# Moving one of three expert-weight loads from SyncE's queue to ScalarE's queue

## The chip, the cores and the metric
The kernel runs on one core of one Trainium2 chip. The metric is the device time of one execution in microseconds (us). The kernel before takes 3116.14 us, the median of 3 runs (3113.87 to 3121.65).

## What is computed
The reference is a diffusion backbone of two layers (DEPTH 2). Each layer mixes 256 latent tokens (and, in the first layer, 256 context tokens as well) with three mixers, and then applies a mixture of experts. Only the experts matter here:

```
def expert_block(args):
    xe, e = args
    return (jax.nn.silu(xe @ w1[e]) * (xe @ w3[e])) @ w2[e]
```

There are 32 experts in a layer; each token goes to 2 of them. `w1` and `w3` are 1024x512 and `w2` is 512x1024, all in float32, so each of the three matrices of an expert has 2 MiB, and a layer reads all 96 of them.

## The kernel before, in words
`stage_moe(nc, K, l)` does the mixture of experts of layer `l`. A first block routes the tokens and sorts them by expert; a second block, the expert loop, is the one that the change touches; a third one weighs and adds the results.

In the expert loop, expert `e` uses the set `s = e % 2` of two sets of three SBUF buffers (`w1[s]`, `w3[s]`, `w2[s]`; `expert_tiles`, L2153). Five engines run side by side and meet at semaphores:

- SyncE (L2493 to L2526) issues the loads. `load_up(sp, e + 2, s, i)` (L2208, the transfer is at L2209) loads `w1` (i = 0) or `w3` (i = 1) of expert e + 2 into the set that expert e used; `load_down` (L2211, L2212) loads `w2`. `body(e, s)` waits, in this order, for `half_up` (TensorE is done with w1 of e), `up` (done with w3) and `down_done` (done with w2), and issues the load that follows from each. All loads go onto SyncE's one DMA queue and are served there in order.
- TensorE (L2537 to L2548) multiplies by w1 and by w3 (`raise_half`, L2219, 32 matmuls each; then `half_up` and `up` rise), turns the result of the expert before (`back`, L2241), waits for `gated`, turns the gated product (`turn_gated`, L2225), waits for `g_copied`, and multiplies by w2 (`lower`, L2235, 16 matmuls; then `down_done` rises). It waits for the landing of w1, w3 and w2 ahead of each (`up_in`, `w2_in`).
- ScalarE (L2583 to L2589) computes the tanh of the gate (L2585) after `half_up`, copies the turned gate out of PSUM (L2587) after `g_turned`, raising `g_copied`, and copies the result (L2589) after `down_done`.
- VectorE forms the gated product (L2625, L2629), takes the tokens of expert e + 2 (`take`, L2615) and stores the turned result (`store`, L2246).

A block of 64 slots holds an expert's tokens. What exceeds 64 is done between expert 15 and expert 16 (MID = 16), in up to `n_over` rounds (L2516, L2561, L2596, L2657), each in set 0, with their number `n` known at run time only; rounds that are not needed are skipped one by one. Around them each engine's loop is split into halves. SyncE's last loop of the first half ends with the loads of expert 15; after the rounds `body(MID - 2, 0, n + 1)` and `body(MID - 1, 1)` (L2522, L2523) load experts 16 and 17. In this input layer 0 has three such rounds and layer 1 none. Experts 0 and 1 are loaded ahead (in layer 0 w3 and w2 of expert 1 at the start of the loop, L2505 to L2507).

Of the kernel before, what the change touches and what calls it, by code (L numbers as in the profile page):

```python
# [24 lines left out]
N_EXP, N_GRP, D_EXP, TOP_K = 32, 4, 512, 2  # L25
# [2127 lines left out]
def expert_tiles(K, l, e, s):  # L2153

    up = lambda kib: K.f(kib, KC * D_EXP).rearrange("p (k f) -> p k f", k=KC)
    down = lambda kib: K.f(kib, 4 * D).rearrange("p (f d) -> p f d", f=4)
    places = (up(104 + 48 * s), up(120 + 48 * s), down(136 + 48 * s))
    return [(dst, K.A[w][l, bass.ds(e, 1)].rearrange("a p (k f) -> p (a k) f", k=k))
            for dst, w, k in zip(places, ("e_w1", "e_w3", "e_w2"), (KC, KC, 4))]


def stage_moe(nc, K, l):
# [24 lines left out]
    with stage(nc, *names) as (rooted, scaled, normed, h_split, slots_ready, rows_made, rows_copied, diags, w_ready, pt_ready, y_rounded, y_split, consts_in, logits, logits_copied, logits_turned, exped, routed, counted, h_turned,  # L2187
# [20 lines left out]
        def load_up(sp, e, s, i):  # L2208
            sp.dma_start(*expert_tiles(K, l, e, s)[i]).then_inc(up_in[s][i], 16)  # L2209

        def load_down(sp, e, s):  # L2211
            sp.dma_start(*expert_tiles(K, l, e, s)[2]).then_inc(w2_in[s], 16)  # L2212
# [15 lines left out]
        def gated_turned(s):  # L2228
            return K.ps[:, 4 * s, HF:2 * HF].rearrange("p (j h t) -> p j h t", j=2, h=2)
# [20 lines left out]
        with nc.Block() as block:  # L2250
# [28 lines left out]
            @block.sync  # L2279
            def _(sp):  # L2280
                K.early.hand_over(sp, 3, consts_in)
                K.early.hand_over(sp, 0, up_in[0][0])
                sp.sem_inc(up_in[0][1], 16)
                K.early.hand_over(sp, 1, w2_in0)
                for i in range(3 - ns):
                    load_up(sp, 1, 1, i)
                if ns == 1:
                    load_down(sp, 1, 1)
                clear_left(sp)
# [198 lines left out]
        with nc.Block() as block:  # L2488
            number = lambda eng: eng.value_load(ints[0:1, OVER_N:OVER_N + 1], min_val=0, max_val=n_over)

            MID = N_EXP // 2

            @block.sync  # L2493
            def _(sp):
                def body(e, s, freed=None):
                    for i, sem in enumerate((half_up, up, down_done)):
                        sp.wait_ge(sem, e + 1)
                        if freed is not None:
                            sp.wait_ge((o_half, o_up, o_down)[i], freed)
                        if i < 2:  # L2500
                            load_up(sp, e + 2, s, i)
                        else:
                            load_down(sp, e + 2, s)

                if ns == 2:  # L2505
                    load_up(sp, 1, 1, 1)
                    load_down(sp, 1, 1)  # L2507
                with sp.Fori(0, MID // 2 - 1) as i:
                    for s in range(2):
                        body(i * 2 + s, s)  # L2510
                n = number(sp)
                for sem in (half_up, up, down_done):
                    sp.wait_ge(sem, MID - 1)
                for sem in (o_half, o_up, o_down):
                    sp.sem_inc(sem, 1)
                with sp.Fori(0, n_over) as b:  # L2516
                    with sp.If(n > b):
                        e = sp.value_load(ints[0:1, bass.ds(b + OVER_E, 1)], min_val=0, max_val=N_EXP - 1)
                        for (dst, src), used, landed in zip(expert_tiles(K, l, e, 0), (o_half, o_up, o_down), (o_in1, o_in3, o_in2)):
                            sp.wait_ge(used, b + 1)  # L2520
                            sp.dma_start(dst, src).then_inc(landed, 16)
                body(MID - 2, 0, n + 1)  # L2522
                body(MID - 1, 1)  # L2523
                with sp.Fori(0, MID // 2 - 1) as i:
                    for s in range(2):
                        body(i * 2 + (MID + s), s)  # L2526
# [52 lines left out]
            @block.scalar  # L2579
            def _(act):  # L2580
                act.preload_act_table(ACT.Exp)

                def expert(e, s):  # L2583
                    act.wait_ge(half_up, e + 1)
                    act.activation(th[s], K.ps[:, 4 * s, 0:HF], ACT.Tanh, scale=0.5).then_inc(tanh_done, 1)  # L2585
                    act.wait_ge(g_turned, e + 1)
                    act.activation(gT[s], gated_turned(s), ACT.Copy).then_inc(g_copied, 1)  # L2587
                    act.wait_ge(down_done, e + 1)
                    act.activation(y[s], K.ps[:, 4 * s + 2, :], ACT.Copy).then_inc(y_out, 1)  # L2589

                with act.Fori(0, MID // 2) as i:
                    for s in range(2):
                        expert(i * 2 + s, s)
                n = number(act)
                act.wait_ge(y_back, MID)
                with act.Fori(0, n_over) as b:  # L2596
                    with act.If(n > b):
                        act.wait_ge(o_half, b + 2)
                        act.wait_ge(o_step, b + 1)
                        act.activation(th[0], K.ps[:, 0, 0:HF], ACT.Tanh, scale=0.5).then_inc(o_tanh, 1)  # L2600
                        act.wait_ge(o_turned, b + 1)
                        act.activation(gT[0], gated_turned(0), ACT.Copy).then_inc(o_copied, 1)
                        act.wait_ge(o_down, b + 2)
                        act.wait_ge(o_back, b + 1)
                        act.activation(y[0], K.ps[:, 2, :], ACT.Copy).then_inc(o_out, 1)
                act.wait_ge(o_back, n + 1)
                with act.Fori(0, MID // 2) as i:
                    for s in range(2):
                        expert(i * 2 + (MID + s), s)

            @block.vector
            def _(v):
# [179 lines left out]
def build(nc, A):  # L2792
# [3 lines left out]
    with ExitStack() as ctx:  # L2796
# [54 lines left out]
        for l in range(DEPTH):  # L2851
            stage_norm_filter(nc, K, l)
            stage_hyena(nc, K, l)
            stage_merge(nc, K, l, 2, first=True)
            stage_attention(nc, K, l)
            stage_merge(nc, K, l, 1, first=False)
            stage_mlstm(nc, K, l)
            stage_merge(nc, K, l, 0, first=False)
            stage_out(nc, K, l)
            stage_moe(nc, K, l)  # L2860
# [124 lines left out]
```

## Time and profile before

| what | us |
|---|---|
| median of 3 runs | 3116.14 (3113.87 to 3121.65) |
| the profiled execution: its time | 3118.74 |
| its span | 3116.9 |
| TensorE busy in it | 2704.1 (87%) |
| VectorE busy | 1391.7 (45%) |
| ScalarE busy | 922.3 (30%) |
| share of SyncE's DMA queue q1 in the time of the 16 DMA engines | 50.5% |

The profile shows one execution; times in it count from the span's start. The busy shares are means over stages with different limits. The expert loops run from about 1215 to 1731 us (layer 0) and from about 2628 to 3084 us (layer 1). In the rows, PE is TensorE, DVE VectorE, ACT ScalarE, SP or SPq SyncE with its queue; "x32" is the number of instructions that a line merges; in square brackets stands the idle time ahead of it and what ended it.

### The profile page before, as it was taken

What the parts mean: (1) busy time and instruction counts of PE and PEld (TensorE: products, weight loads), DVE (VectorE), ACT (ScalarE), POOL (GpSimd) and SP (SyncE); (2) the same over time, 40 slices, a digit from 0 to 9 for tenths busy, and PEclk for the clock granted to TensorE, in tenths of its full rate; (3) what the DMA queues carried; (4) which work ended last, traced back from release to release, by engine and by line L of the source; (5) the groups of instructions that cost most, each with busy time, mean ns of one, the idle gap of its engine ahead of it and who ended that gap; (6) DMA issues with size and microseconds to landing.
All of it is one profiled execution on the core that took longest, in us unless ns stands there. A gap on an engine that the chain in (4) does not pass through costs nothing. (4 is left out here: it accounts for less than half of the span.)

```text
span 3116.9 us, 40798 instructions
## 1 busy us (share of the span) xinstructions
PE 2704.1 (87%) x15599; PEld 1960.7 (63%) x15599; DVE 1391.7 (45%) x2540; ACT 922.3 (30%) x1596; POOL 0.2 (0%) x4
## 2 busy tenths in 40 slices
PE   6998999889998988887888888788789988987886
PEld 3887766567787766443444558766679886444444
DVE  6556655566555843111111666644474554111112
ACT  4223244433443231100000253344434453100001
POOL 0000000000000000000000000000000000000000
PEclk9999999999999998999899989999889999999999
DMA  6113411043211533999999312621162246999995
GB/s 251 56 66 134 153 41 54 14 182 111 79 68 55 202 144 163 428 429 386 413 429 429 125 62 88 239 82 54 53 230 95 68 145 268 429 428 428 428 429 213
DMA packets 59495, 635.11 MB, mean 204 GB/s; under 512 B 7855, under 2 KB 9841, under 8 KB 11377
## 3 DMA queue, kind: packets, MB, share of 16 engines
q1 hardware_dynamic: 59376, 633.55, 50.5%
q8 instruction: 72, 1.18, 0.2%
q14 instruction: 47, 0.38, 0.0%
HBM read 632.48 MB, written 1.05 MB: 203 GB/s over the span
## 5 line engine op out<-in xcount | busy, mean ns | idle before, releaser
L191 PE MATMUL ps<-rounded,rounded 128*128 128x256 f32 (+1 forms) x1856 | 639.6, 345 | 68.5 <-DVE rounded L182 38.0
L192 PE MATMUL ps<-rounded,rounded 128*128 128x256 f32 (+1 forms) x1856 | 629.0, 339 | 0.0
L193 PE MATMUL ps<-rounded,rounded 128*128 128x256 f32 (+1 forms) x1856 | 628.5, 339 | 0.0
L2219 PE MATMUL ps<-high_arena,low_arena 128*64 128x256 f32 x4288 | 499.0, 388 | 126.0 <-DMA high_arena<-in_e_w 95.5
L2219 PEld LDWEIGHTS ps<-high_arena,low_arena 128*64 128x64 f32 x4288 | 315.9, 139 | 330.6 <-DMA high_arena<-in_e_w 111.2
L182 DVE TENSOR_TENSOR rounded<-low_arena,rounded 128x1024 fp32r<-128x1024 f32 (+3 forms) x344 | 369.5, 1097 | 250.5 <-ACT rounded L178 245.9
L191 PEld LDWEIGHTS ps<-rounded,rounded 128*128 128x128 f32 x1856 | 360.3, 194 | 114.2 <-DVE rounded L182 40.1
L193 PEld LDWEIGHTS ps<-rounded,rounded 128*128 128x128 f32 x1856 | 360.2, 194 | 36.4
L192 PEld LDWEIGHTS ps<-rounded,rounded 128*128 128x128 f32 x1856 | 360.6, 194 | 35.6 <-issue 0.5
L178 ACT ACTIVATE rounded<-low_arena 128x1024 fp32r<-128x1024 f32 (+3 forms) x344 | 313.6, 950 | 198.6 <-PE ps L193 113.9
L167 PE MATMUL ps<-high_arena 128*128 128x256 f32 (+3 forms) x1072 | 262.2, 397 | 42.2 <-DVE high_arena L551 12.9
L2235 PE MATMUL ps<-high_arena,low_arena 128*64 128x512 f32 x1072 | 244.8, 598 | 31.7 <-ACT low_arena L2587 30.3
L167 PEld LDWEIGHTS ps<-high_arena 128*128 128x128 f32 x1072 | 194.3, 194 | 96.4 <-issue 31.0
L2625 DVE SCALAR_TENSOR_TENSOR low_arena<-low_arena,ps 128x256 f32<-128x256 f32 x64 | 27.0, 421 | 488.0 <-ACT low_arena L2585 488.0
L2235 PEld LDWEIGHTS ps<-high_arena,low_arena 128*64 128x64 f32 x1072 | 71.1, 136 | 162.4 <-issue 114.7
L1355 PE MATMUL ps<-rounded,rounded 128*128 128x512 f32 (+1 forms) x368 | 149.1, 405 | 4.2 <-ACT high_arena L1486 2.3
L1357 PE MATMUL ps<-rounded,rounded 128*128 128x512 f32 (+1 forms) x368 | 138.2, 376 | 0.0
L1356 PE MATMUL ps<-rounded,rounded 128*128 128x512 f32 (+1 forms) x368 | 137.8, 374 | 0.0
L2629 DVE SCALAR_TENSOR_TENSOR low_arena<-low_arena,ps 128x256 f32<-128x256 f32 x64 | 27.0, 421 | 226.5 <-PE ps L2219 226.5
L2587 ACT ACTIVATE low_arena<-ps 128x256 f32<-128x256 f32 x64 | 24.5, 383 | 319.2 <-PE ps L2225 319.2
L2589 ACT ACTIVATE low_arena<-ps 128x512 f32<-128x512 f32 x64 | 38.2, 597 | 240.3 <-PE ps L2235 240.3
L2585 ACT ACTIVATE low_arena<-ps 128x256 f32<-128x256 f32 x64 | 24.5, 383 | 264.7 <-PE ps L2219 264.7
(384 smaller groups left out, 2737.6 us busy)
## 6 DMA issues: line engine op xcount, KB each, us to landing
high_arena<-in_e_w SPq DMA_DIRECT2D x201, 2048.0 KB, 25.4
low_arena<-in_d_wm SPq DMA_DIRECT2D x48, 1024.0 KB, 4.8
high_arena<-in_d_modlater SPq DMA_DIRECT2D x40, 1024.0 KB, 4.9
low_arena<-in_d_wml SPq DMA_DIRECT2D x32, 1024.0 KB, 4.9
low_arena<-in_d_wh SPq DMA_DIRECT2D x16, 1536.0 KB, 6.5
low_arena<-in_d_wa SPq DMA_DIRECT2D x16, 1536.0 KB, 6.7
low_arena<-in_d_wo SPq DMA_DIRECT2D x8, 1024.0 KB, 5.4
low_arena<-in_d_modfirst SPq DMA_DIRECT2D x3, 2048.0 KB, 27.3
```

The lines of the kernel that those rows point to most:

```text
L167: last = pe.matmul(out, lhs(k), rhs(k), start=(k == 0), stop=(k == n - 1))
L178: return act.activation(hi, raw, ACT.Copy)
L182: return v.tensor_tensor(lo, raw, hi.bitcast(F32), ALU.subtract)
L191: pe.matmul(out, l_hi, r_hi, start=(k == 0), stop=False)
L192: pe.matmul(out, l_lo, r_hi, start=False, stop=False)
L193: last = pe.matmul(out, l_hi, r_lo, start=False, stop=(k == n - 1))
L1355: pe.matmul(out, w_hi[:, k, :], K.Hhi[:, k, t:], start=(k == 0), stop=False)
L1356: pe.matmul(out, w_lo[:, k, :], K.Hhi[:, k, t:], start=False, stop=False)
L1357: last = pe.matmul(out, w_hi[:, k, :], K.Hlo[:, k, t:], start=False, stop=(k == KC - 1))
L2219: last = pe.matmul(K.ps[h * S:h * S + S, 4 * s + i, 0:HF], xg[s][:, k, :], w[:, k, h * HF:h * HF + HF], start=(k == 0), stop=(k == KC - 1))
L2235: last = pe.matmul(K.ps[h * S:h * S + S, 4 * s + 2, :], gT[s][:, f % 2, f // 2, :], w2[s][:, f, h * 512:h * 512 + 512], start=(f == 0), st ...
L2589: act.activation(y[s], K.ps[:, 4 * s + 2, :], ACT.Copy).then_inc(y_out, 1)
```

## The change
SyncE no longer issues w3 (the second up matrix). ScalarE issues it for expert e + 2, on its own DMA queue, right behind its copy of expert e's turned gate. In each half the last two experts have no such load (`following=False`), so ScalarE's loops have one turn fewer and two experts written out; the loads of w3 for experts 16 and 17 come from ScalarE, behind its wait for the last overflow round. SyncE's `body` keeps w1 and w2, each with its old wait.

```
                 def body(e, s, freed=None):
-                    for i, sem in enumerate((half_up, up, down_done)):
-                        sp.wait_ge(sem, e + 1)
-                        if freed is not None:
-                            sp.wait_ge((o_half, o_up, o_down)[i], freed)
-                        if i < 2:
-                            load_up(sp, e + 2, s, i)
-                        else:
-                            load_down(sp, e + 2, s)
+                    sp.wait_ge(half_up, e + 1)
+                    if freed is not None:
+                        sp.wait_ge(o_half, freed)
+                    load_up(sp, e + 2, s, 0)
+                    sp.wait_ge(down_done, e + 1)
+                    if freed is not None:
+                        sp.wait_ge(o_down, freed)
+                    load_down(sp, e + 2, s)
...
-                def expert(e, s):
+                def expert(e, s, following=True):
...
                     act.activation(gT[s], gated_turned(s), ACT.Copy).then_inc(g_copied, 1)
+                    if following:
+                        load_up(act, e + 2, s, 1)
                     act.wait_ge(down_done, e + 1)
                     act.activation(y[s], K.ps[:, 4 * s + 2, :], ACT.Copy).then_inc(y_out, 1)

-                with act.Fori(0, MID // 2) as i:
+                with act.Fori(0, MID // 2 - 1) as i:
                     for s in range(2):
                         expert(i * 2 + s, s)
+                for s in range(2):
+                    expert(MID - 2 + s, s, following=False)
...
                 act.wait_ge(o_back, n + 1)
-                with act.Fori(0, MID // 2) as i:
+                for s in range(2):
+                    load_up(act, MID + s, s, 1)
+                with act.Fori(0, MID // 2 - 1) as i:
                     for s in range(2):
                         expert(i * 2 + (MID + s), s)
+                for s in range(2):
+                    expert(N_EXP - 2 + s, s, following=False)
```

## Rows read from the trace of the kernel before
**Rows 1.** The page's second part: DMA engines' busy tenths in 40 slices of 78 us.
```profile
DMA  6113411043211533999999312621162246999995
```
**Rows 2.** Windows view: per stretch PE, PEld, DVE, ACT, POOL, PEclk, DMA share, GB/s.
```profile
1222.00:1440.00 218.00, 185.79 (x1346) 98.34 (x1342) 29.84 (x61) 21.82 (x48) 0.00 (x0) 1.00 1.01 429
1500.00:1722.00 222.00, 184.87 (x1334) 99.61 (x1336) 29.57 (x61) 20.84 (x46) 0.00 (x0) 0.98 1.01 428
2633.00:3076.00 443.00, 371.20 (x2684) 197.78 (x2682) 59.88 (x123) 42.28 (x93) 0.00 (x0) 0.99 1.00 426
```
**Rows 3.** The page's sixth part: expert loads, count, size, median us to landing.
```profile
high_arena<-in_e_w SPq DMA_DIRECT2D x201, 2048.0 KB, 25.4
```
**Rows 4.** DMA queues in 2660 to 2835: packets, MB, share of 16 engines.
```profile
q1 hardware_dynamic: 5141, 74.93, 100.6%
q8 instruction: 1, 0.02, 0.0%
```
**Rows 5.** Waits of PE in 2660 to 2835: total us, times, longest.
```profile
PE ps L2219 <- DMA high_arena<-in_e_w: 20.3, 18, 1.2
```
**Rows 6.** Timeline, layer 0: one early expert with its matrices already there.
```profile
1230.56 7.08 PE L2219 MATMUL ps<-high_arena,low_arena 128*64 128x256 f32 x64
...
1238.63 0.38 ACT L2587 ACTIVATE low_arena<-ps 128x256 f32<-128x256 f32 x1 [4.02 <-PE ps L2225]
...
1239.07 3.65 PE L2235 MATMUL ps<-high_arena,low_arena 128*64 128x512 f32 x16 [0.47 <-ACT low_arena L2587]
...
1242.77 0.60 ACT L2589 ACTIVATE low_arena<-ps 128x512 f32<-128x512 f32 x1 [3.75 <-PE ps L2235]
```
**Rows 7.** Timeline, end of layer 1's loop: the last expert, and the next stage's start.
```profile
3068.18 3.67 PE L2219 MATMUL ps<-high_arena,low_arena 128*64 128x256 f32 x32 [1.12 <-DMA high_arena<-in_e_w]
...
3072.98 3.67 PE L2219 MATMUL ps<-high_arena,low_arena 128*64 128x256 f32 x32 [1.13 <-DMA high_arena<-in_e_w]
...
3081.79 0.60 ACT L2589 ACTIVATE low_arena<-ps 128x512 f32<-128x512 f32 x1 [3.75 <-PE ps L2235]
...
3084.48 0.34 DVE L2694 TENSOR_SCALAR low_arena<-pidx 128x1 f32<-128x1 f32 x4 [0.54 <-PEq L2488]
```
**Rows 8.** DMA issues in 2632:2634, 2634:2638, 1484:1487, 1488:1490, 1494:1494.4: us to landing last.
```profile
high_arena<-in_e_w SPq DMA_DIRECT2D x1, 2048.0 KB, 8.3
high_arena<-in_e_w SPq DMA_DIRECT2D x1, 2048.0 KB, 9.9
high_arena<-in_e_w SPq DMA_DIRECT2D x1, 2048.0 KB, 8.2
high_arena<-in_e_w SPq DMA_DIRECT2D x1, 2048.0 KB, 9.6
high_arena<-in_e_w SPq DMA_DIRECT2D x1, 2048.0 KB, 9.3
```
**Rows 9.** Timeline, middle of layer 0: overflow rounds two and three, loads of experts 16, 17.
```profile
1462.54 8.81 PE L2219 MATMUL ps<-high_arena,low_arena 128*64 128x256 f32 x64 [2.27 <-DVE low_arena L2661]
...
1480.12 8.81 PE L2219 MATMUL ps<-high_arena,low_arena 128*64 128x256 f32 x64 [2.26 <-DVE low_arena L2661]
...
1485.52 3.84 SPq L2209 DMA_DIRECT2D high_arena<-in_e_w  x2
...
1494.18 0.33 SPq L2212 DMA_DIRECT2D high_arena<-in_e_w  x1
...
1495.59 0.69 DVE L2246 COPY low_arena<-ps 128x512 f32 x1 [6.12 <-PE ps L2241]
1505.31 0.43 DVE L2615 COPY low_arena<-low_arena 128x512 f32 x1 [9.02 <-issue]
```
**Rows 10.** Timeline, middle of layer 1: end of expert 14, first loads for expert 16.
```profile
2832.13 0.60 ACT L2589 ACTIVATE low_arena<-ps 128x512 f32<-128x512 f32 x1 [3.75 <-PE ps L2235]
...
2835.94 0.82 SPq L2209 DMA_DIRECT2D high_arena<-in_e_w  x2
...
2838.02 3.67 PE L2219 MATMUL ps<-high_arena,low_arena 128*64 128x256 f32 x32 [1.14 <-DMA high_arena<-in_e_w]
```

## The prediction
> **What bounds the kernel now.** I began with the DMA line of the page: nines in slices 17 to 22 and 35 to 39, which are the two expert loops [rows 1]. The windows view of those stretches shows the DMA engines' share at 1.00 to 1.01 and 426 to 429 GB/s [rows 2]: the loops are bound by the transfers, not by TensorE. A 2 MiB matrix takes 2.097 MB / 428 GB/s = 4.9 us, an expert's three 14.7 us. TensorE's own chain for an expert whose matrices are there is shorter: from its first matmul at 1230.56 to the copy of the result at 1242.77 is 12.2 us, with the gate's copy over after 8.45 (1238.63 + 0.38) [rows 6]. So in the bound stretch TensorE waits for DMA ahead of each up matrix, some 1.1 us at a time [rows 5]. A load lands 25.4 us after its issue [rows 3], while one issued onto an idle queue takes 8.2 or 8.3 [rows 8]: three and a half transfers of 4.9 stand ahead of it. Hence the rule for what follows: issuing a load later costs nothing as long as something is queued. Time is lost only (a) where the DMA engines run empty, and (b) between the last landing and the last expert's result.
>
> **The change, part by part.**
>
> *The issue itself.* 60 loads move to ScalarE. One costs SyncE 0.33 us of issue (the load at 1494.18 [rows 9]). On ScalarE it stands behind the gate's copy and ahead of the copy of the result, where ScalarE waits 3.75 us for TensorE [rows 6]: cost 0, and up to 3.4 us more per issue would be hidden. What queues behind it (L2589, then TensorE's turn of that result, done only after the next expert's up matmuls) has still more slack. SyncE loses a wait that never held anything else up: 0.
>
> *The later issue.* w3 of e + 2 is issued after the gate's copy (8.45 us after the expert's first matmul) instead of after `up` (after about 7.1 [rows 6]): 1.4 us later, with 25 us in hand: 0. The tightest place is layer 1's start, where the queue is empty: w1 of expert 2 lands after 8.3, w3 after 9.9 us [rows 8]. Issued 1.4 later onto an idle queue it would land at 9.7: 0, at most 1.4.
>
> *The order of landing.* This decides. Before, one queue served w1, w3, w2, w1, w3, w2. Now w3 has a queue without the SyncE backlog ahead of it. The trace never shows two data queues at once, so I bound it: a w3 load lands after 25.4 us (as though in line, [rows 3]), or after 8.3 (wholly ahead, [rows 8]). A fetch packet on queue q8 got through in a stretch that q1 alone filled to 100.6% [rows 4]; it is one packet, and a weak sign that another queue is not put behind q1's backlog. I take the middle, in which the queues take turns: w3 then lands some 8.3 + 4.9 = 13.2 us after issue, far ahead of its use.
>
> The Trainium skill, page "DMA: Bandwidth & Descriptors", section "Queues, rings and completion order", has each engine go round-robin between its queues, packet by packet; the trace has no case of it, and by it the sum would be the one of taking turns below.
>
> In the steady state this is harmless. Let expert e's w1 land at 0. Its w3 is there already. w3 of e + 2 is issued at 8.5 and moves from 10.5 to 20.3 at half rate; one expert earlier the same held until 5.6. So w2 of e lands at 7.7 (2.8 by 5.6, 2.1 more at full rate), before TensorE needs it at 8.5, and w1 of e + 1 at 14.7: still 14.7 per expert.
>
> *The end of a run of loads.* It is not harmless here. Let T be the last landing, the same as before, since the bytes are the same. Before, w3 of expert 31 landed at 3072.98 and the last result was copied at 3081.79 [rows 7], so with w2 landing at 3072.98 + 4.9 = 3077.9 = T, the end was T + 3.9. Now the last two to land are w1 (T - 4.9) and w2 (T), and all of the expert's chain stands behind w1: T - 4.9 + 12.2 = T + 7.3. Expert 30 is out of the way: its w1 lands 12.6 before the last one's. The next stage waits for this [rows 7], so +3.4. Bounds: 0 if w3 stays in line, 5.8 if it goes wholly ahead (two chains of 12.2 after T - 14.7). This holds at the end of layer 0, of layer 1, and at the end of layer 0's first half, whose drain leads into overflow rounds 17.6 us apart (1462.54 to 1480.12 [rows 9]), more than the 14.7 of their loads, so that they pass the delay on. 3 x 3.4 = **10.2 us**.
>
> *Middle of layer 0.* SyncE issues w1 of 16 at 1485.5, w3 at 1489.0 (the two within 3.84 us), w2 at 1494.18 [rows 9]; they land after 8.2, 9.6 and 9.3 us [rows 8]. Without w3, the second transfer in line is w2, onto an empty queue: it lands at 1494.2 + 8.2 = 1502.4 where w3 landed at 1498.7: **+3.7 us**. Here w3 of 16 comes later still: VectorE takes 9.0 us to skip the 12 unused rounds [rows 9], and ScalarE skips them too before it may issue. That costs nothing more, as w2, w1, w2 of experts 16 and 17 keep the engines busy until about 1512.
>
> *Middle of layer 1.* No overflow. w2 of 15 lands at 2838.02 + 4.9 = 2842.9 [rows 10]. By the schedule above expert 14 ends 5.3 us before that, at 2837.6, not at 2832.1. SyncE's next load came 3.8 us after expert 14 (2835.94 [rows 10]), so now at 2841.4, and lands alone at 2849.7 instead of 2847.8 in line: **+1.9 us** (0 if w3 stays in line). ScalarE's w3 of 16 and 17 come behind; three SyncE transfers cover them.
>
> Sum: 10.2 + 3.7 + 1.9 = 15.8 us. The profiled execution would go from 3118.74 to 3134.5; it lies 2.6 above the median, so the median goes from 3116.14 to **3132** (+0.5%). About 0.3% (9.3 us) is what a measurement of this kernel can tell from no change.
>
> **The rivals.**
>
> *w3 stays in line (not slower).* If a second queue's packets are taken in the order of issue, the tails are as before; what is left is 3.7 in the middle of layer 0, and the time is 3116.1 + 3.7 = 3120, the same within 0.3%. It decides if a w3 load still takes about 25 us to land. For it: only the 25.4 us that the backlog costs now. Against: nothing in the trace ties the order of two queues. Chance 0.22.
>
> *Two queues move more bytes per second (faster).* The loads take 883 us in the three stretches; the rate would have to rise by 15.8 / 883 = 1.8%, to 436 GB/s, to cancel the costs, and by 2.9% for the time to fall to 3106. Against: the engines' share is 1.00 to 1.01 on one queue [rows 2], so there are no gaps to fill. Chance 0.07.
>
> The Trainium skill, same page, section "Issuing engines are not separate DMA queues", says that several issuers only save sequencer time; the trace agrees so far that 0.33 us of issue is nothing here, and by it the gain is 0.
>
> *TensorE's clock falls in the longer wait (slower still).* Its waits of twice 1.1 us per expert become one of 2.5 (14.7 - 12.2). After an idle time of 2.27 us 64 up matmuls took 8.81 us instead of 7.08 [rows 6, 9]. A chain of 13.9 is still under 14.7, but expert 30 or 14 would then run 1.3 into the last one's chain: 3 x 1.3 = 3.9 more, 3136. Chance 0.13.
>
> *The forecast itself:* 0.58.
>
> **How the numbers follow.** Slower by over 0.3% takes the forecast, the clock rival and a part of the line rival with two tails misjudged: 0.70. Same: 0.24. Faster: 0.06. The range runs from the line rival less half its cost (3118) to tails at their upper bound, 3 x 5.8 + 3.7 + 1.9 = 23.0, and the clock's 3.9 on top (3143).
>
> **What would show it.** Right: w3 lands about 13 us after issue on ScalarE, w1 and w2 still about 25; DMA at 428 GB/s in the stretches; one DMA wait of 2.5 us per expert ahead of w1 and none ahead of w3; 12 us from the last expert's first up matmul to its result; a hole of 4 us in the transfers behind 1492. Wrong: landings of 25 us for w3 (the line rival), a rate above 435 or below 420, or waits of TensorE ahead of the down matmuls in every expert, since w2 has only 0.8 us to spare.

## The result, and the profile after

The changed kernel takes 3136.79 us, the median of 5 runs (3131.09 to 3141.95), against 3116.14 (5 runs, 3113.87 to 3125.7): the ratio is 1.0059, with a 95% interval of 1.0042 to 1.0077. The prediction was 3132, in a range of 3118 to 3143, slower. The profiled execution took 3141.95 us with a span of 3140.1, so it is 5 us above its median, where the one of before was 2.6 above its own.

The page's third and sixth part of the changed kernel: the queues (packets, MB, share of the 16 DMA engines' time) and the expert loads (count, KB each, median us from issue to landing).

```profile
q1 hardware_dynamic: 50736, 507.72, 40.7%
q10 hardware_dynamic: 8640, 125.83, 9.5%
...
high_arena<-in_e_w SPq DMA_DIRECT2D x141, 2048.0 KB, 23.4
high_arena<-in_e_w ACTq DMA_DIRECT2D x60, 2048.0 KB, 13.9
```

A second queue, q10, carries the 60 w3 loads. They land after 13.9 us; SyncE's own wait 23.4, where all of them took 25.4 before [rows 3]. So w3 does not stay in line, and it is not served wholly ahead either: 13.9 is close to the 13.2 of queues that take turns.

The windows view of the two loops, with the columns of [rows 2]:

```profile
1222.00:1440.00 218.00, 185.90 (x1341) 102.92 (x1338) 28.79 (x60) 20.88 (x46) 0.00 (x0) 0.97 1.01 428
1500.00:1728.00 228.00, 185.74 (x1288) 101.68 (x1286) 29.86 (x61) 20.49 (x45) 0.00 (x0) 0.93 1.00 424
2650.00:3094.00 444.00, 375.62 (x2628) 209.54 (x2626) 59.29 (x121) 41.96 (x92) 0.00 (x0) 0.95 1.00 424
```

The transfers still bound the loops, at the same rate where they run (428 GB/s). Nothing in the steady state pays or gains: from the first up matmul of layer 0 to the last landing for expert 15 it takes 217.6 us, 218.0 before. TensorE's granted clock is somewhat lower in all three stretches (0.97, 0.93 and 0.95 against 1.00, 0.98 and 0.99 [rows 2]).

The waits of TensorE between 2660 and 2835 us (total us, times, longest), which answer to [rows 5]:

```profile
PE ps L2219 <- DMA high_arena<-in_e_w: 15.4, 5, 3.7
PE ps L2235 <- DMA high_arena<-in_e_w: 6.9, 4, 1.8
PE ps L2235 <- ACT low_arena L2587: 3.8, 8, 0.5
```

Eighteen waits of 1.1 us ahead of the up matrices have become five of 2.0 to 3.7 us ahead of w1, none ahead of w3, and four ahead of w2, where there were none.

To see where the time went I read, in every trace, when the result of each expert is copied out (L2589 before, L2591 after). From the first to the last copy, the loop of layer 0 takes 498.3 us before and 509.1 after, that of layer 1 440.9 and 448.1: **18.0 us** of the 23.2 that lie between the two spans. The same numbers of all kernels below; the last three columns are the time from the last landing of a run of loads (its issue in the timeline plus its time to landing) to the last result, at the ends with expert 15 and 31 of layer 0 and expert 31 of layer 1:

```
us between copies of the result      L0: 0-15  L0: 15-31  L1: 0-31   sum    against   last landing to last
                                                                            before    result: 15, 31, 31
before                                 208.0     290.3     440.9    939.2              4.0    4.0    4.0
changed                                211.1     298.0     448.1    957.2    +18.0     7.5    7.5    7.5
changed, second trace                  211.2     297.8     449.9    958.9    +19.7     7.5    7.5    7.5
one queue, w3 as late                  207.6     290.4     441.3    939.3     +0.1     4.0    4.0    4.0
changed, 16 and 17 by SyncE            215.6     294.3     446.5    956.4    +17.2    10.2    8.9    7.5
changed, 15 and 31 by SyncE            208.4     295.9     444.7    949.0     +9.8     4.7    4.8    4.8
changed, 15, 16, 17, 31 by SyncE       208.4     290.9     443.6    942.9     +3.7     4.7    4.8    5.2
w2 on ScalarE's queue                  213.2     294.2     448.0    955.4    +16.2     9.7    9.1    8.9
w1 on ScalarE's queue                  209.9     293.1     445.3    948.3     +9.1     6.2    8.1    6.2
w1 there, 15 and 31 by SyncE           209.0     289.9     442.8    941.7     +2.5     5.4    4.0    5.4
before, 17 ahead of the rounds         207.6     295.6     440.9    944.2     +5.0     4.0    4.0    4.0
```

**The end of a loop.** The timeline of the changed kernel at the end of layer 1, beside [rows 7]:

```profile
3093.26 7.13 PE L2219 MATMUL ps<-high_arena,low_arena 128*64 128x256 f32 x64 [1.25 <-DMA high_arena<-in_e_w]
...
3105.52 0.60 ACT L2591 ACTIVATE low_arena<-ps 128x512 f32<-128x512 f32 x1 [3.75 <-PE ps L2235]
```

The last wait for a transfer is now that for w1 of expert 31, at 3093.26, and the whole expert stands behind it: 64 up matmuls in one piece, and the result 12.3 us later. Before, the last wait was for w3, and the result came 8.8 us after it [rows 7]. The last load of layer 1, its issue and its time to landing, first before, then changed:

```profile
3052.41 0.33 SPq L2212 DMA_DIRECT2D high_arena<-in_e_w  x1
high_arena<-in_e_w SPq DMA_DIRECT2D x1, 2048.0 KB, 25.4
```
```profile
3078.14 0.33 SPq L2212 DMA_DIRECT2D high_arena<-in_e_w  x1
high_arena<-in_e_w SPq DMA_DIRECT2D x1, 2048.0 KB, 19.9
```

The last landing is at 3077.8 and at 3098.0, and the last result comes 4.0 us after it before, 7.5 us in the changed kernel; the other two ends show the same.

**The middle of layer 0.** Timeline and windows of the changed kernel there, beside [rows 9]:

```profile
1491.94 0.34 SPq L2209 DMA_DIRECT2D high_arena<-in_e_w  x1
...
1500.60 0.34 SPq L2212 DMA_DIRECT2D high_arena<-in_e_w  x1
...
1506.00 0.84 ACTq L2209 DMA_DIRECT2D high_arena<-in_e_w  x2
```
```profile
1496.00:1500.00 4.00, 3.53 (x18) 1.20 (x18) 0.00 (x0) 0.38 (x1) 0.00 (x0) 1.00 0.63 266
1500.00:1504.00 4.00, 1.17 (x8) 0.42 (x4) 0.69 (x1) 0.60 (x1) 0.00 (x0) 0.98 0.57 180
1504.00:1508.00 4.00, 0.00 (x0) 0.00 (x0) 0.00 (x0) 0.00 (x0) 0.00 (x0) 0.50 1.00 430
```

After w1 of expert 16 (issued at 1491.94) nothing is queued until 1500.60. The engines moved 266 and 180 GB/s where 428 were to be had: 1.5 + 2.3 = 3.8 us lost. ScalarE's two loads come at 1506.0, 5.4 us after SyncE's, behind the skipped rounds.

**The middle of layer 1**, beside [rows 10]:

```profile
2828.00 8.81 PE L2219 MATMUL ps<-high_arena,low_arena 128*64 128x256 f32 x64 [3.70 <-DMA high_arena<-in_e_w]
...
2841.72 7.08 PE L2219 MATMUL ps<-high_arena,low_arena 128*64 128x256 f32 x64
...
2853.93 0.60 ACT L2591 ACTIVATE low_arena<-ps 128x512 f32<-128x512 f32 x1 [3.75 <-PE ps L2235]
...
2857.76 0.35 SPq L2209 DMA_DIRECT2D high_arena<-in_e_w  x1
```
```profile
2852.00:2856.00 4.00, 2.96 (x20) 1.35 (x18) 0.00 (x0) 0.60 (x1) 0.00 (x0) 1.00 1.04 442
2856.00:2860.00 4.00, 4.00 (x41) 3.19 (x38) 0.42 (x1) 0.38 (x1) 0.00 (x0) 1.00 0.53 180
2860.00:2864.00 4.00, 3.53 (x30) 2.15 (x28) 1.11 (x2) 0.38 (x1) 0.00 (x0) 1.00 1.01 422
...
2892.00:2896.00 4.00, 3.53 (x18) 1.28 (x20) 0.43 (x1) 0.38 (x1) 0.00 (x0) 1.00 0.96 352
2896.00:2900.00 4.00, 4.00 (x38) 2.49 (x36) 0.00 (x0) 0.60 (x1) 0.00 (x0) 1.00 1.00 406
```

Expert 14 is late, SyncE's first load of the second half comes 3.8 us after it as before, and now the queues have run empty by then: 180 GB/s for 4 us, 2.3 us lost. A smaller hole follows 36 us later: 352 and 406 GB/s, 0.9 us. The clock has a part in the first one: the up matmuls of expert 13 took 8.81 us for 7.08, so expert 14 started at 2841.72 without a wait, 1.6 us after its w1 had landed (2840.1).

### The profile page after: what moved, and what is told of

Read it like the earlier page. It is cut to its first block and busy times, and to the rows that moved or that the text cites. A ratio compares the mean times of both kernels' runs of the same rounds, so it can differ in the third digit from the quotient of the medians.

```text
span 3140.1 us, 40810 instructions
## 1 busy us (share of the span) xinstructions
PE 2725.6 (87%) x15599; PEld 1988.6 (63%) x15599; DVE 1391.6 (44%) x2540; ACT 922.9 (29%) x1596; POOL 0.2 (0%) x4
## 5 line engine op out<-in xcount | busy, mean ns | idle before, releaser
L2219 PE MATMUL ps<-high_arena,low_arena 128*64 128x256 f32 x4288 | 518.7, 403 | 115.8 <-DMA high_arena<-in_e_w 85.6
L2219 PEld LDWEIGHTS ps<-high_arena,low_arena 128*64 128x64 f32 x4288 | 340.2, 146 | 313.9 <-issue 119.8
L2235 PEld LDWEIGHTS ps<-high_arena,low_arena 128*64 128x64 f32 x1072 | 74.6, 137 | 169.4 <-issue 121.0
L2591 ACT ACTIVATE low_arena<-ps 128x512 f32<-128x512 f32 x64 | 38.2, 597 | 250.7 <-PE ps L2235 250.7
## 6 DMA issues: line engine op xcount, KB each, us to landing
high_arena<-in_e_w SPq DMA_DIRECT2D x141, 2048.0 KB, 23.4
high_arena<-in_e_w ACTq DMA_DIRECT2D x60, 2048.0 KB, 13.9
```

The lines of the kernel that those rows point to most:

```text
L2219: last = pe.matmul(K.ps[h * S:h * S + S, 4 * s + i, 0:HF], xg[s][:, k, :], w[:, k, h * HF:h * HF + HF], start=(k == 0), stop=(k == KC - 1))
L2235: last = pe.matmul(K.ps[h * S:h * S + S, 4 * s + 2, :], gT[s][:, f % 2, f // 2, :], w2[s][:, f, h * 512:h * 512 + 512], start=(f == 0), st ...
```

## The experiments

My theory was that the loss is made of two things only: w3 lands ahead of its place and so TensorE has more left to do when a run of loads ends, and the transfers have holes in the middle of the layers. The rivals: that issuing later costs by itself, that a second queue costs by itself, that it is all in the middle, and that it is TensorE's clock.

**One queue, but as late.** From the kernel before:

```diff
                     for i, sem in enumerate((half_up, up, down_done)):
                         sp.wait_ge(sem, e + 1)
+                        if i == 1:
+                            sp.wait_ge(g_copied, e + 1)
```

> One queue as before; SyncE only waits for the copied gate (g_copied) before it issues w3, so w3 is issued as late as in the changed kernel, but in line. Theory (the loss comes from w3 overtaking w1 and w2, and from the hole in the middle of layer 0): the backlog of 25 us hides the later issue, time within 2 us of before (ratio 0.999 to 1.001), last result 3.9 us after the last landing. Rival (the later issue itself costs): 10 us or more slower than before, about as the changed kernel.

Measured: ratio 0.9992 (0.9981 to 1.0004), 3113.36 against 3115.33 us; the loops take 939.3 us against 939.2. The later issue costs nothing while the loads stand in line.

**The middle undone.** From the changed kernel: `body` may issue w3 too, and does for experts 16 and 17; ScalarE's two loads there are gone.

```diff
+                    if third:
+                        sp.wait_ge(up, e + 1)
+                        if freed is not None:
+                            sp.wait_ge(o_up, freed)
+                        load_up(sp, e + 2, s, 1)
...
-                body(MID - 2, 0, n + 1)
-                body(MID - 1, 1)
+                body(MID - 2, 0, n + 1, third=True)
+                body(MID - 1, 1, third=True)
...
-                for s in range(2):
-                    load_up(act, MID + s, s, 1)
```

> The changed kernel, but w3 of experts 16 and 17 is issued by SyncE as before. Theory: only the hole in the transfers in the middle of layer 0 goes, 3.7 us, so some 14 us slower than before (ratio about 1.0045); the time from the last result of the first half to the last of the second half of layer 0 falls from 298.0 to about 294.3 us, layer 1 stays as in the changed kernel. Rival (the middle carries most of the loss, since ScalarE issues there only after all overflow rounds): the loss falls to 5 us or less.

Measured: ratio 1.0045 (1.0027 to 1.0064). The second part of layer 0 takes 294.3 us, the number expected, against 298.0. That it fits to the tenth is luck: from the end of the last round's up matmuls to the last landing it takes 236.1 us, as before, against 240.1 in the changed kernel, so the hole was worth 4.0; the rounds took 1.0 us less in this execution, and expert 30 met the lower clock (8.81 us for its up matmuls), so that the last result came 8.9 us after the last landing and not 7.5. The sum of the loops hides the gain (956.4 against 957.2), because in this execution the first half of layer 0 took 4.5 us more than in the changed kernel. Of these 1.7 are only the start of the count: its first expert ran at the full clock (7.13 us for 8.81), so its first result came sooner. The timeline of this run shows the rest, at expert 14:

```profile
1413.19 0.60 ACT L2596 ACTIVATE low_arena<-ps 128x512 f32<-128x512 f32 x1 [4.98 <-PE ps L2235]
1416.76 10.11 PE L2219 MATMUL ps<-high_arena,low_arena 128*64 128x256 f32 x64 [3.60 <-DMA high_arena<-in_e_w]
...
1431.80 7.08 PE L2219 MATMUL ps<-high_arena,low_arena 128*64 128x256 f32 x64
```

TensorE had waited 3.60 us for w1, and the 64 up matmuls behind the wait took 10.11 us where they take 7.08 at the full clock: that is the rival of the falling clock. In this trace 17 waits for w1 were followed by slow up matmuls; most of that is made up by a shorter wait later, but here it costs, since expert 15 starts behind it with no wait at all.

**The tails undone.** From the changed kernel: w3 of experts 15 and 31 by SyncE in line (the last turn of each loop is written out, and ScalarE has no load there).

```diff
-                with sp.Fori(0, MID // 2 - 1) as i:
+                with sp.Fori(0, MID // 2 - 2) as i:
                     for s in range(2):
                         body(i * 2 + s, s)
+                body(MID - 4, 0)
+                body(MID - 3, 1, third=True)
...
+                for s in range(4):
+                    expert(MID - 4 + s, s % 2, following=(s == 0))
```

> The changed kernel, but w3 of the last expert of each half (15 and 31) is issued by SyncE in line. Theory: the last result comes 3.9 us after the last landing again, not 7.3, at three places: 10.2 us come back, and with them most of the hole in the middle of layer 1 (about 2 us), so some 4 to 6 us slower than before (ratio about 1.0015). Rival (two queues beside each other lower the rate or make TensorE wait in the steady state): nothing comes back at these places beyond 3 us, the ratio stays at 1.0045 or more.

Measured: ratio 1.0023 (1.0009 to 1.0036), 3122.02 us; the loops lose 9.8 us instead of 18.0. Four loads of 60, two in each layer, put back in line bring back 8 us. That is less than the 12 expected: the last result comes 4.7 to 4.8 us after the last landing, not 3.9; the second part of layer 0 still loses 5.6 us, though its hole was put at 3.7; and layer 1 still loses 3.8, as its transfers end 452.1 us after its first up matmul (452.9 in the changed kernel, 449.2 before), so the hole in its middle has not gone.

**Both undone.** The two edits together: eight loads go back to SyncE, and 52 still run on ScalarE's queue (by the page; the expectation has 56).

> The changed kernel with both of the foregoing: w3 of experts 15, 16, 17 and 31 by SyncE, the other 56 by ScalarE on its own queue. Theory: all terms of the loss are gone though two queues still share the engines, time within 3 us of before (ratio 0.999 to 1.001). Rival (the second queue itself costs): still 10 us or more slower than before.

Measured: ratio 1.0015 (1.0004 to 1.0025), 3121.61 against 3115.33 us; the loops lose 3.7 us. That is a little outside the 3 us expected, and far from the rival's 10. The first half of layer 0 is back (+0.4), its second part too (+0.6); 2.7 us remain in layer 1. A part of them is at its start: the windows of this run,

```profile
2641.00:2645.00 4.00, 3.31 (x16) 1.26 (x18) 0.59 (x2) 0.38 (x1) 0.00 (x0) 1.00 0.92 369
2645.00:2649.00 4.00, 4.00 (x36) 2.44 (x34) 0.00 (x0) 0.60 (x1) 0.00 (x0) 1.00 0.95 381
```

against the same places of the kernel before:

```profile
2636.00:2640.00 4.00, 3.25 (x16) 1.26 (x18) 0.64 (x2) 0.38 (x1) 0.00 (x0) 1.00 1.02 428
2640.00:2644.00 4.00, 4.00 (x36) 2.39 (x34) 0.00 (x0) 0.60 (x1) 0.00 (x0) 1.00 0.98 422
```

show (59 + 41) / 428 x 4 = 0.9 us lost where the queues are still empty and the later issue is felt. So 14 of the 18 us that the loops lose are gone with four loads of each layer put back, and in the loops the second queue by itself costs at most the rest.

**Another matrix overtakes: w2.** SyncE issues w1 and w3 (and all three for 16 and 17); ScalarE issues w2.

```diff
                     act.activation(y[s], K.ps[:, 4 * s + 2, :], ACT.Copy).then_inc(y_out, 1)
+                    if following:
+                        load_down(act, e + 2, s)
```

> One matrix on ScalarE's queue again, but w2 instead of w3 (issued behind the copy of the result; experts 16 and 17 by SyncE). Theory (what is late at the end of a run of loads is what stands behind the last landing): now w3 of the last expert lands last, at T, and the result follows 8.8 us behind it instead of 3.9: 3 x 4.9 = 14.7 us, and 2 to 3 us of holes in layer 1, so 15 to 18 us slower than before (ratio about 1.0053), and no hole in the middle of layer 0. Rival (the cost lies in the hole and in ScalarE's lateness, not in which matrix overtakes): within 6 us of before.

Measured: ratio 1.0051 (1.0036 to 1.0066); the loops lose 16.2 us. The end of layer 1 in its timeline:

```profile
3087.81 3.67 PE L2219 MATMUL ps<-high_arena,low_arena 128*64 128x256 f32 x32 [1.60 <-DMA high_arena<-in_e_w]
...
3096.62 0.60 ACT L2591 ACTIVATE low_arena<-ps 128x512 f32<-128x512 f32 x1 [3.75 <-PE ps L2235]
```

The last wait is for w3, now the last transfer of all, and the result follows 8.8 us later, as expected. It loses about as much as the changed kernel (16.2 to 18.0 us) without any hole in the middle of layer 0: from the last round's up matmuls to the last landing it takes 236.4 us, 236.1 before.

**Another matrix overtakes: w1.** SyncE issues w3 and w2 (and all three for 16 and 17); ScalarE issues w1 behind the tanh, no later than before.

```diff
                     act.activation(th[s], K.ps[:, 4 * s, 0:HF], ACT.Tanh, scale=0.5).then_inc(tanh_done, 1)
+                    if following:
+                        load_up(act, e + 2, s, 0)
```

> One matrix on ScalarE's queue again, but w1 (issued behind the tanh, as early as before; experts 16 and 17 by SyncE). Theory: w1 overtakes, w3 and w2 of the last expert land at T - 4.9 and T as before, so the last result comes 3.9 us after the last landing and nothing is lost: within 3 us of before (ratio 0.999 to 1.001), though 56 loads still run beside SyncE's queue. Rival (any overtaking matrix costs, or the second queue does): 8 us or more slower than before.

Measured: ratio 1.0024 (1.0014 to 1.0034); the loops lose 9.1 us. A miss: I had counted the last expert only. The end of layer 1:

```profile
3077.45 3.67 PE L2219 MATMUL ps<-high_arena,low_arena 128*64 128x256 f32 x32 [1.97 <-DMA high_arena<-in_e_w]
...
3086.04 7.08 PE L2219 MATMUL ps<-high_arena,low_arena 128*64 128x256 f32 x64
...
3098.26 0.60 ACT L2593 ACTIVATE low_arena<-ps 128x512 f32<-128x512 f32 x1 [3.75 <-PE ps L2235]
```

TensorE waits last at 3077.45, for w3 of expert **30**; w1 of 31, issued 9.8 us after it, has shared the engines with it and landed with it. From there it has the rest of 30 and all of 31 to do without a pause, 20.8 us. So the theory has to be put more widely: a matrix that is in SBUF ahead of its place has pushed others back, TensorE's work lags behind by a part of that transfer, and at the end of a run of loads the lag shows, whichever matrix it was. The last result comes later behind the last landing than before by 3.5 us with w3, by 4.9 to 5.8 with w2 and by 2.2 to 4.1 with w1; why it is most with w2 and least with w1 is open.

**w1 with the last one in line.** The foregoing, with w1 of experts 15 and 31 by SyncE.

```diff
-                with sp.Fori(0, MID // 2 - 1) as i:
+                with sp.Fori(0, MID // 2 - 2) as i:
                     for s in range(2):
                         body(i * 2 + s, s)
+                body(MID - 4, 0)
+                body(MID - 3, 1, every=True)
...
+                for s in range(4):
+                    expert(MID - 4 + s, s % 2, following=(s == 0))
```

> As the run with w1 on ScalarE's queue (which was 0.24% slower where 0 was expected), but w1 of experts 15 and 31 by SyncE in line. Theory, mended: what is lost is the TensorE work still undone when the transfers end; w1 of 31 ahead of its place pushes w3 and w2 of expert 30 back, so TensorE is late with 30. With the last w1 in line this goes: about half of the loss comes back, 2 to 5 us slower than before (ratio 1.0005 to 1.0015), and the last result comes 6.6 to 7.5 us after the transfers of layer 1 drop off, as before (6.6), not 8.5. Rival (the second queue costs in the steady state): the ratio stays at 1.0024.

Measured: ratio 1.0007 (0.9994 to 1.0020); the loops lose 2.5 us instead of 9.1. That is what the wider form asked for, for the loops and the ratio. The last part of the expectation came only at one end of three: from the last landing to the last result it takes 4.0 us at the end of layer 0, as before, but 5.4 at the other two.

**The changed kernel again**, unedited, for a second trace.

> The changed kernel once more, one look. Theory: from the first to the last result of the two expert loops it takes 957 us again (939.2 before), within 4 us. Rival (part of the loss is TensorE's clock falling in a longer wait near the end of a run of loads, which comes and goes): that sum moves by more than 4 us from one execution to the next, and where it is longer, expert 14 or 30 shows 64 up matmuls in more than 8 us.

Measured: 958.9 us in the loops, within 4 of 957.2. Many experts of both executions met the lower clock: 14 of 30 waits ahead of 64 up matmuls in the first trace, 17 of 26 in this one, were followed by 8.5 to 10.1 us in place of 7.1. One of them in this execution:

```profile
2841.95 8.55 PE L2219 MATMUL ps<-high_arena,low_arena 128*64 128x256 f32 x64 [3.59 <-DMA high_arena<-in_e_w]
```

It is expert 14 of layer 1 (1.5 us more than 7.08), and expert 15 starts behind it without a wait; the hole in the middle of layer 1 is 4.7 us here (176 GB/s for 8 us) for 2.3, and layer 1's loop is 1.8 us longer than in the first trace (449.9 to 448.1). At the three ends, on the other hand, the last two experts ran at the full clock in both traces (7.08 to 7.13 us), and the last result came 7.5 us after the last landing each time. So the clock rival is a part of the loss that comes and goes, of one to a few us, and not its main cause.

**A try at a faster kernel.** The three rounds of overflow in layer 0 leave holes in the transfers, also before. From the kernel before: the loads of expert 17, into buffers that are free by then, ahead of the rounds and on ScalarE's queue.

```diff
-                body(MID - 1, 1)
...
+                for i in range(2):
+                    load_up(act, MID + 1, 1, i)
+                load_down(act, MID + 1, 1)
                 n = number(act)
                 act.wait_ge(y_back, MID)
```

> The kernel before, but the three loads of expert 17, whose buffers are free once expert 15 is done, are issued by ScalarE ahead of the overflow rounds instead of by SyncE behind them. Theory: in layer 0 they fill the holes that the transfers have during the three rounds (some 8 us between 1444 and 1500 of the trace of before), and 4 to 8 us go from layer 0's loop, 0 to 2 from layer 1 (ratio about 0.998). Rival (they delay the rounds' own loads by their turns, and the rounds are what decides): no faster than before, or up to 5 us slower.

Measured: ratio 1.0012 (1.0003 to 1.0021); layer 0's loop takes 5 us more, layer 1's the same. A miss, and the rival's case. The timeline of the rounds,

```profile
1455.03 5.35 PE L2235 MATMUL ps<-high_arena,low_arena 128*64 128x512 f32 x16 [2.94 <-DMA high_arena<-in_e_w]
1464.80 5.36 PE L2219 MATMUL ps<-high_arena,low_arena 128*64 128x256 f32 x32 [3.08 <-DMA high_arena<-in_e_w]
1472.67 5.35 PE L2219 MATMUL ps<-high_arena,low_arena 128*64 128x256 f32 x32 [2.52 <-DMA high_arena<-in_e_w]
```

shows three waits of 2.5 to 3.1 us for the rounds' own loads, each with slower matmuls behind it. From the first round's up matmuls to the last's it takes 52.8 us, 45.1 before, and only 2.4 come back between there and the last landing (233.7 us for 236.1). The windows after the rounds,

```profile
1505.00:1510.00 5.00, 0.00 (x0) 0.00 (x0) 0.00 (x0) 0.00 (x0) 0.00 (x0) 0.50 0.67 285
1510.00:1515.00 5.00, 2.73 (x14) 1.79 (x16) 0.85 (x2) 0.00 (x0) 0.00 (x0) 0.50 0.01 3
1515.00:1520.00 5.00, 5.00 (x40) 3.40 (x38) 0.42 (x1) 0.38 (x1) 0.00 (x0) 0.79 0.21 43
```

show the holes again, 11 us of them, now behind the rounds: with expert 17 already there, nothing is left to load until expert 16 has been worked on. No version beat the kernel before.

## Why the prediction was right

**What bounds the loops:** right. The transfers do, before and after, and a load may be issued later as long as others are queued (ratio 0.9992 with w3 as late on one queue).

**The issue itself, 0:** right. ScalarE issues in 0.34 us, and its wait behind it is still 3.75 us. **The later issue at the start of layer 1, 0 to 1.4:** 0.7 us of transfers lost in the changed kernel (378 GB/s in the 20 us from its first load on, 392 before), 0.9 in the run with both undone.

**Order of landing:** right in kind and size, 13.9 us to landing for 13.2, and 23.4 for "about 25" on SyncE's queue. The round-robin that the Trainium skill states (page "DMA: Bandwidth & Descriptors", section "Queues, rings and completion order") agrees with the 13.9 us.

**Steady state:** no cost, as said, but not the even picture that I drew. The copies of the results come 12.0 to 18.6 us apart, not 14.7 each; only about half of the experts wait for w1, up to 3.7 us and not 2.5 each; and 13 of 64 wait for w2, which I had put 0.8 us clear of its need. On the average it is still 14.7 where the transfers bound the loop.

**The tails, 3 x 3.4:** right. From the last landing to the last result it takes 7.5 us for 4.0 at each of the three ends, 3.5 more (7.3 for 3.9 predicted), with the last two experts at the full clock. The result comes 12.3 us after w1 of the last expert (12.2 predicted); w3 of only two experts of each layer put back in line brought back 8.2 us of the loops. The reason given was too narrow, as the run with w1 shows: it is not the last expert's own matrices that count but the work that TensorE is behind by.

**The middle of layer 0, 3.7:** right; 3.8 read from the windows, and from the last round's up matmuls to the last landing 4.0 came back when it was undone alone, 5.1 when it was undone with the tails (241.3 to 236.2 us).

**The middle of layer 1, 1.9:** mis-sized. The first hole is 2.3 us in one trace and 4.7 in the other, and layer 1 as a whole grew by 7.2 us where 3.4 + 1.9 = 5.3 were predicted: 3.5 of tail, 2.3 and 0.9 of holes and 0.7 at the start make 7.4. This makes most of the step from 15.8 to 18.0 in the loops. That 2.3 lies near 1.9 is luck in part: w1 of expert 14 landed 19.6 us ahead of the last landing, where the schedule had 17.5, and the slow clock of expert 13 took 1.6 of that back.

**The rest:** the median moved by 20.65 us, 4.9 more than the 15.8 predicted and 2.7 more than the loops show; the interval of the ratio, 13 to 24 us, takes in both. In the profiled executions 5 us lie outside the loops, which I had not predicted; where 3.5 of them lie stands below, their cause is open.

**The rivals:** w3 in line (0.22) is out by 13.9 us of landing. A higher rate (0.07) is out by 428 GB/s; here the Trainium skill (same page, section "Issuing engines are not separate DMA queues"), by which a second issuing engine only saves time of issue, agrees with the trace. The clock rival (0.13) is half right: after its longer waits TensorE did meet the lower clock, again and again, but in neither trace of the changed kernel at one of the three ends that I had priced. It cost in the middle of layer 1, some 1.5 us, and 2.7 us at one end in the run with the middle undone; I had put 1.3 at each of three places.

## What to carry to other kernels

Where transfers bound a loop, as here, a load that is moved to a second queue does not come earlier for free: it takes its bandwidth from loads that are needed sooner, so the order of landing should be the order of use. Judge such a change where its run of loads ends or starts anew, by the work that is undone when the last byte lands and by the time in which nothing is queued; the steady state shows neither. And a load that waits for another engine's loop or skipped rounds belongs on the queue whose engine gets there first.

## What the runs showed of the hardware

**The clock after a wait for data.** In the kernel before, TensorE waited 85 times for an up matrix, 1.0 to 1.2 us each, and the matmuls behind were never slower. In the two traces of the changed kernel, 31 of 56 waits ahead of 64 up matmuls were followed by 8.5 to 10.1 us in place of 7.1. It is not the length of the wait alone. Two waits of the first trace, of almost the same length (the second stands above, in the middle of layer 1):

```profile
2710.46 7.13 PE L2219 MATMUL ps<-high_arena,low_arena 128*64 128x256 f32 x64 [3.69 <-DMA high_arena<-in_e_w]
...
2828.00 8.81 PE L2219 MATMUL ps<-high_arena,low_arena 128*64 128x256 f32 x64 [3.70 <-DMA high_arena<-in_e_w]
```

Behind the second one the granted clock was 0.50 (1.2 of 2.4 GHz):

```profile
2829.00:2831.00 2.00, 2.00 (x12) 1.41 (x10) 0.00 (x0) 0.00 (x0) 0.00 (x0) 0.50 0.94 401
```

The 15 shortest of the 56 waits, 0.6 to 2.0 us, were all followed by 7.13; in the run with w1 on ScalarE's queue, four waits of 2.0 us were followed by 5.36 us for 32 matmuls that take 3.67 at the full clock. Two short waits per expert, as one queue gives them, were always followed by the full clock; one long one was followed by the lower clock more often than not.

**A stretch that the change doesn't touch.** Between 870 and 950 us, in layer 0's mixers, the granted clock was 1.00 before and 0.96 in both traces of the changed kernel. In the windows view, first the kernel before:

```profile
910.00:950.00 40.00, 36.83 (x164) 29.35 (x162) 25.64 (x47) 15.33 (x26) 0.00 (x0) 1.00 0.16 53
```

then the changed one:

```profile
910.00:950.00 40.00, 38.10 (x160) 30.20 (x159) 24.11 (x41) 15.67 (x26) 0.00 (x0) 0.96 0.15 53
```

From the mixer's L1935 to the output stage's L1247, which lie around this stretch, the changed kernel takes 276.9 us (831.4 to 1108.3), 273.4 before (831.8 to 1105.2): 3.5 us lost. The granted clock in this stretch was also 0.96 in the kernel with both edits undone and in the two with w1 on ScalarE's queue (in one of them 0.96 up to 910 us, 0.99 up to 950 and 0.96 up to 990), and 1.00 in the other five. So it goes with the program and not with the execution, as far as two traces of one program tell, and it may make up some us of the 4.7 by which the kernel with both undone stays slower by its ratio (6.3 by the medians). What sets it was not tried.
